# MLP waits moved and large buffers rounded to 512 bytes in a two-layer streaming encoder

## The diff under test

In the up part a free signal now follows the first tile of every unit, the first unit included; there it stands for the last slot of the chunk before, and the wait in front of it is for that chunk's down tiles. The signal and wait at the end of the down part stay only in a layer's last chunk. In the down part the first three tiles wait for an older `act_lo` at their start, and for the newest one in front of their fourth k block. The start of `x` and the start of the region that holds activations, mixer buffers and attention buffers are rounded up to 512 bytes. The forget weights are padded to 80 columns in place of 176, and their products use 32 weight columns and 32 output partitions in place of 128.

```diff
+    place[0] = (place[0] + 511) // 512 * 512
     region_x = place[0]
     x = sb("x", [128, KB * T])
     region_h = place[0]
...
     nm_parts = sb("nm_parts", [128, 2, 9])
 
+    place[0] = (place[0] + 511) // 512 * 512
     region_a = place[0]
...
-    wf_raw, e = at("wf_raw", [128, 176], F32, e)
-    wf_hi, e = at("wf_hi", [128, 176], F32R, e)
-    wf_lo, e = at("wf_lo", [128, 176], F32R, e)
+    wf_raw, e = at("wf_raw", [128, 80], F32, e)
+    wf_hi, e = at("wf_hi", [128, 80], F32R, e)
+    wf_lo, e = at("wf_lo", [128, 80], F32R, e)
...
-                            last = mm(ps[:, 6 + g % 2, 0:GW], w[:, 6 * k:6 * k + 128],
+                            last = mm(ps[0:32, 6 + g % 2, 0:GW], w[:, 6 * k:6 * k + 32],
...
                         last.then_inc(up_ps, 1)
-                        if b and g == 0:
-
-                            pe.wait_ge(up_ps, n * 12 + b * 3)
+                        if g == 0:
+                            if b:
+                                pe.wait_ge(up_ps, n * 12 + b * 3)
+                            else:
+                                pe.wait_ge(down_ps, n * 24)
                             pe.sem_inc(w_used, 1)
...
                     if i < 3:
 
-                        pe.wait_ge(up_lo, n * 12 + (11 + g))
+                        pe.wait_ge(up_lo, n * 12 + (3 * g + 4 if first else g + 8))
                     for k in range(FB):
+                        if i < 3 and k == FB - 1:
+                            pe.wait_ge(up_lo, n * 12 + (11 + g))
                         for z, (w, low) in enumerate(w_all):
...
-                pe.wait_ge(down_ps, n * 24 + 24)
-                pe.sem_inc(w_used, 1)
+                if last_one:
+                    pe.wait_ge(down_ps, n * 24 + 24)
+                    pe.sem_inc(w_used, 1)
...
-    a["w_forget"] = c(np.concatenate([wf, np.zeros((L, 128, 128), np.float32)], 2))
+    a["w_forget"] = c(np.concatenate([wf, np.zeros((L, 128, 32), np.float32)], 2))
```

## What the kernel has to compute

```python
D_MODEL, BATCH, SEQ, DEPTH, DEC_BATCH, DEC_SEQ = 1024, 1, 1024, 2, 1, 32
D_FF = 4 * D_MODEL

def _trunk_layer(x, c, pos, k_pos, past, lam_init, ...):
    mod = jax.nn.silu(c) @ w_ada + b_ada
    sh1, sc1, g1, sh2, sc2, g2 = jnp.split(mod[:, None, :], 6, axis=-1)
    h = _rmsnorm(x, norm1_g) * (1.0 + sc1) + sh1
    mix, new_state = _token_mixers(h, ...)   # retention, forgetting attention, differential attention
    x = x + g1 * (mix @ w_out)
    h = _rmsnorm(x, norm2_g) * (1.0 + sc2) + sh2
    x = x + g2 * (jnp.square(jax.nn.relu(h @ w_up)) @ w_down)
    return x, new_state

# in _token_mixers: the forget gate, six columns of w_in
logf = jax.nn.log_sigmoid(ff.astype(jnp.float32) + b_forget.astype(jnp.float32))
```

## Where the time went without the edit

| what | value |
|---|---|
| time, median of 3 runs | 3442.34 us (3439.36 to 3443.48) |
| the profiled execution | 3441.87 us, span 3440.1 us |
| TensorE matmul busy (PE) | 3254.3 us, 95% |
| VectorE busy (DVE) | 1730.8 us, 50% |
| ScalarE busy (ACT) | 949.0 us, 28% |
| GpSimd busy (POOL) | 876.6 us, 25% |
| share of the chain that ended last, PE | 80% |
| of it L1359 (down) and L1334 (up) | 20% and 19% |
| idle of PE before L1359, all runs of the line | 8.4 us |
| idle of PE before L1334, all runs of the line | 10.1 us |
| granted TensorE clock, mean | 0.979 |

### Its profile

How to read it: one execution, slowest core, us unless ns; L and a number is a source line. 1 busy time by engine, 2 the same in 40 slices (tenths; PEclk the granted TensorE clock), 3 DMA queues, 4 the chain that set the end, 5 groups by cost and what they waited for, 6 DMA issues and landing times.

```text
span 3440.1 us, 50000 instructions
## 1 busy us (share of the span) xinstructions
PE 3254.3 (95%) x19286; PEld 2928.3 (85%) x19286; DVE 1730.8 (50%) x3073; ACT 949.0 (28%) x1698; POOL 876.6 (25%) x478
## 2 busy tenths in 40 slices
PE   6999987899999999999999999989999999999998
PEld 3988877566789999999989888966677999999997
DVE  4745356565476555555583542146545633333335
ACT  3142111565351111111131311237534311111112
POOL 1312312121222223222322123212213132232221
PEclk8999998999999999999999999999999999999999
DMA  5513566533212222222222115663331011111112
GB/s 206 180 41 126 166 193 227 172 76 81 55 44 80 86 74 79 84 81 73 76 72 76 33 49 170 208 167 78 70 76 40 29 44 49 43 43 44 47 43 69
DMA packets 135684, 313.64 MB, mean 91 GB/s; under 512 B 52716, under 2 KB 73524, under 8 KB 132448
## 3 DMA queue, kind: packets, MB, share of 16 engines
q1 hardware_dynamic: 90848, 224.38, 22.0%
q10 hardware_dynamic: 44672, 87.03, 7.7%
HBM read 240.24 MB, written 57.90 MB: 87 GB/s over the span
## 4 chain that ended last, share of the span: by engine, by line
PE 80%; DVE 9%; ACTq 4%; DMA 3%; ACT 2%; issue 2%; SPq 1%; DVEq 0%; POOL 0%; POOLq 0%
PE ps L1359 20%; PE ps L1334 19%; PE ps L1275 9%; PE ps L998 6%; PE ps L1054 4%; PE ps L1252 4%; PE ps L1145 3%; PE ps L1188 3%; PE ps L1208 3%; PE ps L980 2%; PE ps L1022 1%; DMA crossed<-straight 1%; DVE act_lo L2372 1%; DVE tn L2002 1%; PE ps L1310 1%
## 5 line engine op out<-in xcount | busy, mean ns | idle before, releaser
L747 POOL CAST w_hi<-raw 128x1024 fp32r<-128x1024 f32 x212 | 230.8, 1089 | 2061.9 <-PEq L1365 489.6
L2187 DVE SCALAR_TENSOR_TENSOR x<-ps,mod,x 128x352 f32<-128x352 f32 (+2 forms) x768 | 353.5, 488 | 423.1 <-PE ps L1359 345.8
L750 POOL TENSOR_TENSOR w_lo<-raw,w_hi 128x1024 fp32r<-128x1024 f32 x212 | 528.1, 2491 | 36.7 <-POOL w_hi L747 36.7
L1359 PE MATMUL ps<-act_hi,w_hi 128*128 128x352 f32 x1536 | 500.9, 326 | 8.4 <-DVE act_lo L2372 8.4
L1359 PE MATMUL ps<-act_lo,w_hi 128*128 128x352 f32 x1536 | 497.9, 324 | 0.0
L1359 PE MATMUL ps<-act_hi,w_lo 128*128 128x352 f32 x1536 | 495.4, 323 | 0.0
L1334 PE MATMUL ps<-h_hi,w_hi 128*128 128x352 f32 x1344 | 434.8, 324 | 10.1 <-DVE x L2187 7.7
L1334 PE MATMUL ps<-h_lo,w_hi 128*128 128x352 f32 x1344 | 431.0, 321 | 0.0
L1334 PE MATMUL ps<-h_hi,w_lo 128*128 128x352 f32 x1344 | 431.0, 321 | 0.0
L1825 ACT ACTIVATE relu_b<-ps,consts 128x352 f32<-128x352 f32 x192 | 106.3, 554 | 1140.5 <-PE ps L1334 1121.0
L1275 PE MATMUL ps<-pT,vb 128*128 128x512 f32 (+5 forms) x1080 | 400.3, 461 | 8.8 <-ACT pT L1739 8.8
(11 more groups left out here) (220 smaller groups left out, 5974.9 us busy)
## 6 DMA issues: line engine op xcount, KB each, us to landing
raw<-in_w SPq DMA_DIRECT2D x212, 512.0 KB, 3.6
ada_next<-in_w_ada SPq DMA_DIRECT2D x48, 512.0 KB, 4.3
ada_w<-in_w_ada SPq DMA_DIRECT2D x24, 512.0 KB, 6.0
kb<-scr_k SPq DMA_DIRECT2D x36, 328.0 KB
kb<-scr_k SPq DMA_DIRECT2D x60, 164.0 KB
qb<-scr_q SPq DMA_DIRECT2D x36, 264.0 KB
ada_nat<-in_w_ada_first SPq DMA_DIRECT2D x8, 1024.0 KB, 20.6
qb<-scr_q SPq DMA_DIRECT2D x60, 132.0 KB
```

The source lines that it names most:

```text
L747: pool.tensor_copy(hi, raw[:, uc % 2, 0:width]).then_inc(pool_hi, 1)
L750: pool.tensor_tensor(lo, raw[:, uc % 2, 0:width], hi.bitcast(F32), ALU.subtract).then_inc(w_ready, 1)
L1359: last = mm(ps[:, i % 6, 0:GW], w[:, k * 256 + o * 128:k * 256 + o * 128 + 128], (act_lo if low else act_hi)[:, k * T + g * GW:k * T + (g ...
L2187: last = v.scalar_tensor_tensor(xs, ps[:, bank, a - g * GW:b - g * GW], gs, xs, ALU.mult, ALU.add)
```

## Measured

Change in run time: -1.3%.

| | before | after |
|---|---|---|
| median | 3440.85 us | 3394.05 us |
| lowest to highest of 4 runs | 3434.1 to 3443.48 us | 3391.3 to 3395.43 us |
| profiled execution, its span | 3441.87, 3440.1 us | 3394.91, 3393.1 us |
| TensorE matmul busy | 3254.3 us | 3234.0 us |
| mean granted TensorE clock | 0.979 | 0.979 |

The ratio of after to before is 0.9866, with a 95% interval of 0.9849 to 0.9883: 47 us less, and the granted clock is the same in both.

A forecast was written before the change was run, and what follows sets the result against it. The prediction took TensorE to bound both MLP stages. From 3442 us it subtracted 10 for the seams, 11 for the third-down-tile break and 5 for aligned buffers, giving 3416 us, with 3398 to 3431 as the range.

The forecast's parts named there:

- TensorE bounds the MLPs: Both MLP stages: TensorE sets the time, with 16 chunks of 576 products each, one starting every 0.16 us.
- The seam between chunks: Between MLP chunks: 1.10 us between starts where 0.16 is usual; 0.7 of 0.94 us saved at 15 places, 10 us.
- The break at the third down tile: Down part, before its third tile: 0.83 us instead of 0.16; the wait vanishes, 0.67 x 16, 11 us.
- The aligned buffers: Down products, 0.1630 us against 0.1599 in the up part: up to 14 us if address is the reason; 5 counted.
- The free signal one tile (3.8 us) later: Weight slot's signal to GpSimd: if its split ran 3.6 us late at 14 seams, gains lost, about 3466 us.
- The narrow forget weights: Forget-weight products: narrower weights don't shorten the 352 columns that pass, so nothing gained.

## Afterwards

### Why the prediction was wrong

**The main cause.** The change made the kernel 47 us faster, in the main in two ways: TensorE no longer stops twice in each MLP chunk (at the seam to the next chunk and in front of the third down tile), and a product that reads the activations starts every 0.1591 us instead of 0.1618 us, because their region begins at a multiple of 512 bytes and no longer 96 past one. With the moved waits alone the kernel took 3412.74 us beside 3438.47 before, 25.7 us less. With the waits moved and the activation region rounded, but not `x`, it took 3395.37 us on the same chip, 17.4 us less again. These two steps make 43.1 us; the first comparison, which has 47, ran apart from them, and the two intervals overlap. Taken in the other order, the layout alone brought 13.1 us (3425.39 us) and the moved waits on top of it 30.0. The forecast of 3416 us had 21 us for the waits and 5 for the layout.

**That TensorE bounds the MLPs: right.** After the change the chain there is TensorE without a gap, 91.59 us a chunk.

**The seam between chunks, where TensorE waits for its own last product before it signals a free weight slot, put at 0.7 us each and 15 of them: right in mechanism, under-sized.** The prediction kept back part of the seam for the loop's branch. The start-to-start time fell from 1.10 to 0.16 us, and the branch left nothing. Counted with the slow first product behind it (starts 2951.20, 2952.30 and 2952.56, so 1.36 us where two steps are 0.32), this seam cost 1.04 us. There are 14 seams, not 15: eight chunks have seven between them, in two layers. The last of each layer cost only 0.77 us, and all 14 together 13.7 us, where the prediction had 10. The Trainium skill, page "TensorE: Matmul & The Clock Gate", section "Architectural detail: the array is 16× 32×32, not 1× 128×128", gives TensorE a queue of 64 instructions. The seam of 0.16 us agrees with work queued across the branch, and the signal described below came 17 products ahead of the engine; no run here varied the queue.

**The break at the third down tile, where TensorE waited for the newest `act_lo`, put at 0.67 us: right in mechanism, a little small.** Nine products now cover the wait, and the start-to-start time fell from 0.83 to 0.16 us. `act_lo` was late because VectorE's subtraction took 2.60 us beside GpSimd's, against a median of 0.526 us, and it still is. With the slow first product behind it the break cost 0.77 us, about 12.5 us over 16 chunks. Both breaks together come to some 26 us from the rows, 25.7 us measured with the waits alone, 21 in the prediction.

**The aligned buffers, counted at a third of 14 us: this is the step that failed, the term that was mis-sized most.** The prediction saw the slower down products and named the address as a possible reason, but hedged it down to 5 us. It is the reason, at nearly the full price: with only the activation region moved 96 bytes, back to its old remainder, a down part went from 45.81 to 46.62 us and the whole kernel from 3395.37 to 3411.12 us, 15.8 us more. The rate was also read a little high, since 43.04 us for 264 products contains the slow product behind the break and the last one's tail; between clean ends it is 46.60 / 288 = 0.1618 us. So the down parts gave 0.79 x 16 = 12.6 us.

**What the layout gave beyond the down parts: the sum had nothing for it, and it isn't settled.** Of the 17.4 us, 4.8 are left. The first down product of the first layer's MLP started at 1054.0 us in the kernel before and at 1054.3 us with the waits alone; it started at 1049.6 us with the whole change, 1049.6 us with the layout alone and 1051.5 us with the layout but the old start of `x`. With the region 32, 64 and 96 bytes past a multiple of 512 it started at 1051.4, 1056.0 and 1053.5 us. From the first layer's last chunk to the second layer's first down product, the kernel before took 1001.8 us, that with the waits alone 1000.3, and that with the whole change 997.2; but the layout alone took 1000.1, and the region 96 bytes past took 997.0. Each figure is one execution, and executions of one kernel lie 4 us and more apart. So a gain of some us ahead of the first layer's MLP is possible but not shown, and none is shown in the second layer. Moving the region back by 96 bytes cost 15.8 us, and the MLPs alone explain 15.5 of them. Waits of TensorE in the kernel before and then in the kernel after, both layers (us in total, times, longest):

```profile
PE ps L1188 <- ACT straight L1643: 19.3, 4, 7.9
```

```profile
PE ps L1190 <- ACT straight L1650: 15.1, 3, 6.2
```

This wait of the projections for `straight`, a buffer that ScalarE fills, is 4.2 us shorter. It was 18.0 us with the waits alone, 17.3 with the layout alone and 18.2, 15.5 and 15.1 at 96, 64 and 32 bytes past, so it doesn't follow the region's start alone.

**The free signal one tile (3.8 us) later, the feared way to lose: no loss, and the delay was mis-sized.** The prediction had GpSimd's split of the weights end 7.5 us into a chunk. At all 14 seams of the kernel after, the split began 1.19 us after the chunk's first product and ended at 4.80 us; in the kernel before it ended at 3.05 to 3.31 us. TensorE's sequencer had given the signal 0.98 us after the chunk's first product, when seven of the tile's 24 had started, and not 3.8 us after it. The weights were due at 11.5 us, and no wait for weights came up in the loops. Chunk after chunk lasted 91.6 us.

**The narrow forget weights, put at nothing: about right.** Their 24 products of the last group took 5.62 us before and 5.54 us after in the first layer, 5.65 and 5.41 in the second. No kernel changed them alone, but with the activation region moved back by 96 bytes and the weights left narrow, 15.8 of the layout's 17.4 us were lost, so little is left for them.

### What to carry to other kernels

In a stage where one engine is busy without pause, compare the start-to-start time of equal instructions that read different buffers; where they differ by a few ns and the shape is the same, the address is a candidate, and moving the region start by 32 to 96 bytes tests it in one run. A signal that a slot is free belongs behind the next tile, where the result it stands for is already old; a wait for the newest data belongs in front of the block that reads it. Where a signal stands in the program doesn't tell when it comes: read the start of the instruction that it releases. A gap's price is the time between starts on both sides of it, less the usual steps, and it includes the slow first instruction behind it.

### What the runs showed of the hardware that was not expected

- The pace of a 352-column float32 product depends on where the region it streams from begins: 0.1591 us at 0 bytes past a multiple of 512, 0.1600 at 32, 0.1603 at 64 and 0.1619 at 96 (45.81, 46.08, 46.16 and 46.62 us for 288). For `x` and `h`, 128 past and 0 past are the same. The products' own operands start a multiple of 128 bytes behind the start of their region (rows of 4224 bytes, groups of 1408), so what was varied is the remainder by 128; that it takes a multiple of 512 is not shown.
- The up part, whose operands lie elsewhere, took 45.95 us in place of 45.79 when the activation region began at 32 or 96 past and `x` and `h` at 0 past. With `x` and `h` at 128 past and the region at 96 past it took 45.79. The reason is not shown.
- A VectorE two-input subtraction of 0.526 us took 2.60 us beside a GpSimd two-input subtraction, and this is what had made TensorE wait for `act_lo`. Of 192 instances, the 62 that overlapped GpSimd's subtraction took over 1 us, and no other did. No kernel moved the two apart; the change only moved the wait.
- TensorE's sequencer gave a signal that stands behind 24 products 0.98 us after the first of them started, when seven had started, at each of the 14 seams.
